# Gate rows of a gated linear attention spread over three groups of lanes, z in one fp32r pass, on eight cores

## What was changed

The gate rows (16 per direction, in high and low parts that are added) used to be taken from PSUM with the factor r, masked and given a bias row, and each z(h) was a plain float32 matmul of them with the `up` table. Now only 64 lanes are taken and masked; a float32 matmul with a table of ones (`spread_gate`) adds the parts and spreads the rows over three groups of lanes; ScalarE rounds them to fp32r (`ext_high`), and VectorE, with a sign per lane, leaves the high part in two groups and the low part in one. The `up` table is laid out in the same three groups, rounded by GpSimd and treated by VectorE with a sign of its own, so one fp32r pass gives z. The sums of squares move from k=2 to k=6 of the gate tile, z(0) from k=6 to k=9 of the first key tile with the spreading at k=4, z(1) from behind the second query tile to k=0 of the second key tile, and scores(0) from k=14 of that tile to behind it, with its blocks in another order. GpSimd makes own_x only after the sums of squares (`s_r_sums`).

```diff
@@ -114,6 +114,8 @@
 MID_F, MID_B = OWN - 1, T + OWN
 S_SCAN, S_EARLIER, S_CARRY = 0, T, T + HALF - OWN
 NSCAN = S_CARRY + 2 * P
+NEXT = P + T
+NGATE = P + 2 + HEADS * DK
 HALF_VALUES = AT * BLOCK
 VALUES = HALF_VALUES + 2 * TT * HEADS * OWN
 
...
@@ -254,10 +256,13 @@
         y_gla, y_att, y_gained = sb("y_gla", [P, PAIRS, OWN]), own_x[:, 0:PAIRS], own_x[:, PAIRS:KD]
         rows = sb("rows", [P, T])
 
+        with nc.sbuf_tensor("z_parts", [P, 6656], F32R) as z_parts:
+            pass
         work = sb("work", [P, 6656])
         stats = work[:, 6528:6560]
 
         act_hi, act_lo = act[:, 0], act[:, 1]
+        spread_ext = psum[:, 6:8].rearrange("p b c -> p (b c)")[:, 2 * T - NEXT:2 * T]
         idn, fold = const[:, C_IDN:C_IDN + P], const[:, C_FOLD:C_FOLD + P]
         av = vbuf[:, 0:2 * HALF_VALUES].rearrange("p (b s a e) -> p b s a e", b=2, s=AT, e=P)
         mix_hi, mix_lo = [mix_parts[:, HALF_VALUES + 1024 * n:HALF_VALUES + 1024 * (n + 1)].rearrange("p (s q) -> p s q", s=TT) for n in range(2)]
...
@@ -273,9 +278,13 @@
         decay = work[:, 1024:1024 + 2 * SPAN].rearrange("p (n s) -> p n s", s=SPAN)
         la = work[:, 2304:2304 + SPAN]
         kd = work[:, 2944:3200].rearrange("p (d b q) -> p d b q", d=2, q=OWN)
-        ext_b = work[:, 3200:3328]
-        ext, up = work[:, 3328:3840], work[:, 3840:4352]
-        gmask, gadd = work[:, 4352:4864], work[:, 4864:5376]
+        ext_parts, up_parts = z_parts[:, 3200:3200 + NEXT], z_parts[:, 3840:4352]
+        ext = work[:, 4352:4352 + NEXT]
+        ext_own, ext_all = ext[:, 0:P], ext[:, P:NEXT]
+        gate_tables = work[:, 4992:4992 + NGATE]
+        spread_rows, ext_sign, up_sign = gate_tables[:, 0:P], gate_tables[:, P:P + 1], gate_tables[:, P + 1:P + 2]
+        up = gate_tables[:, P + 2:NGATE]
+        gmask = work[0:OWN, 5888:6400]
         ke = work[:, 4352:4864]
         mix, mix_later = [work[:, 4864 + 256 * n:5120 + 256 * n].rearrange("p (s q) -> p s q", s=TT) for n in range(2)]
         grow = work[:, 5376:5632].rearrange("p (d b q) -> p d b q", d=2, q=OWN)
...
@@ -453,12 +464,15 @@
 
             pool.wait_ge(s_act_lo, QUARTER)
             pool.wait_ge(s_x_square, 2)
-            pool.dma_start(up, gate_up).then_inc(s_gate_tables, 16)
+            pool.dma_start(gate_tables, gate_up).then_inc(s_gate_tables, 16)
             pool.dma_start(gmask, gate_mask).then_inc(s_gate_tables, 16)
-            pool.dma_start(gadd, gate_add).then_inc(s_gate_tables, 16)
+            pool.dma_start(ext, gate_add).then_inc(s_gate_tables, 16)
             pool.dma_start(scan_t, scan_mask).then_inc(s_gate_tables, 16)
+            pool.wait_ge(s_gate_tables, 64)
+            nc.gpsimd.tensor_copy(up_parts, up).then_inc(s_up_hi, 1)
 
             pool.wait_ge(s_act_lo, KD)
+            pool.wait_ge(s_r_sums, 1)
             nc.gpsimd.tensor_tensor(own_x[:, :, :], act_hi[:, :, 0:OWN].bitcast(F32), act_lo[:, :, 0:OWN].bitcast(F32), ALU.add).then_inc(s_own_x, 1)
             for h in range(HEADS):
 
...
@@ -520,6 +534,11 @@
                 eng.wait_ge(s_tile_done, M_AV[b][-1] + 1)
                 for s in range(AT):
                     nc.scalar.activation(vbuf[:, HALF_VALUES * b + BLOCK * s:HALF_VALUES * b + BLOCK * (s + 1)], psum[:, s], ACT.Copy, scale=r_tok[:, s:s + 1]).then_inc(s_v_rows, 1)
+
+            def ext_high():
+
+                eng.wait_ge(s_ext_spread, 1)
+                nc.scalar.copy(ext_parts, spread_ext).then_inc(s_ext_hi, 1)
 
             def gate_logs(h):
 
...
@@ -611,6 +630,7 @@
             split(M_GK[0])
             root(r_all[:, :], s_inverse, 1, s_rms)
             value_rows(0)
+            ext_high()
             gate_logs(0)
             split(M_GK[1])
             gate_exps(0)
...
@@ -874,16 +894,18 @@
 
             def between(m, k):
 
-                if m == M_GATE and k == 2:
+                if m == M_GATE and k == 6:
                     sum_squares()
-                elif m == M_GK[0] and k == 6:
+                elif m == M_GK[0] and k == 4:
+                    spread_gate()
+                elif m == M_GK[0] and k == 9:
                     z(0)
+                elif m == M_GK[1] and k == 0:
+                    z(1)
                 elif m == M_GK[1] and k == 3:
                     turn(0)
                 elif m == M_GK[1] and k == 13:
                     z(2)
-                elif m == M_GK[1] and k == 14:
-                    scores(0)
                 elif m == M_GK[2] and k == 5:
                     scores(1)
                 elif m == M_GK[2] and k == 10:
...
@@ -912,8 +934,8 @@
 
             def after(m):
 
-                if m == M_GQ[1]:
-                    z(1)
+                if m == M_GK[1]:
+                    scores(0)
                 elif m == M_GR1[3]:
                     scores(3)
                 elif m == M_OG[2]:
...
@@ -1005,26 +1027,46 @@
                     last = nc.tensor.transpose(psum[:, bank_of(M_GV[b][0]), 256 + P * t:256 + P * (t + 1)], rows[:, P * t:P * (t + 1)], idn)
                 last.then_inc(s_turned, 1)
 
+            def spread_gate():
+                pe.wait_ge(s_ext, 1)
+                nc.tensor.matmul(psum[:, 7], spread_rows, ext_all, start=True, stop=True)
+                nc.tensor.matmul(psum[:, 6, T - P:T], spread_rows, ext_own, start=True, stop=True).then_inc(s_ext_spread, 1)
+
             def z(h):
-                pe.wait_ge(s_ext, 1)
+                pe.wait_ge(s_ext_parts, 1)
+                pe.wait_ge(s_up_parts, 1)
                 if h:
                     pe.wait_ge(s_la, h)
                 c = slice(DK * h, DK * (h + 1))
-                nc.tensor.matmul(psum[:, 7], up[:, c], ext, start=True, stop=True)
-                nc.tensor.matmul(psum[:, 6, P * h:P * (h + 1)], up[:, c], ext_b, start=True, stop=True).then_inc(s_z, 1)
+                nc.tensor.matmul(psum[:, 7], up_parts[:, c], ext_parts[:, P:NEXT], start=True, stop=True)
+                nc.tensor.matmul(psum[:, 6, P * h:P * (h + 1)], up_parts[:, c], ext_parts[:, 0:P], start=True, stop=True).then_inc(s_z, 1)
 
             def scores(h):
 
                 pe.wait_ge(s_decayed, 7 * (h + 1))
                 both = qd.rearrange("p d q -> p (d q)")
-                for b in range(2):
-                    c = HALF * b
-                    nc.tensor.matmul(psum[OWN:P, HEAD_BANKS[h], c:c + P], ke[:, c + OWN:c + P], both, start=True, stop=True)
-                    for d in range(2):
-                        nc.tensor.matmul(psum[0:OWN, HEAD_BANKS[h], c + OWN * d:c + OWN * (d + 1)], kd[:, d, b], qi[:, d], start=True, stop=True)
-                for c in (P, HALF + P):
-                    last = nc.tensor.matmul(psum[:, HEAD_BANKS[h], c:c + P], ke[:, c:c + P], both, start=True, stop=True)
-                last.then_inc(s_scores, 1)
+
+                def far_blocks():
+
+                    for c in (P, HALF + P):
+                        last = nc.tensor.matmul(psum[:, HEAD_BANKS[h], c:c + P], ke[:, c:c + P], both, start=True, stop=True)
+                    return last
+
+                def near_blocks():
+
+                    for b in range(2):
+                        c = HALF * b
+                        last = nc.tensor.matmul(psum[OWN:P, HEAD_BANKS[h], c:c + P], ke[:, c + OWN:c + P], both, start=True, stop=True)
+                        for d in range(2):
+                            last = nc.tensor.matmul(psum[0:OWN, HEAD_BANKS[h], c + OWN * d:c + OWN * (d + 1)], kd[:, d, b], qi[:, d], start=True, stop=True)
+                    return last
+
+                if h == 0:
+                    far_blocks()
+                    near_blocks().then_inc(s_scores, 1)
+                else:
+                    near_blocks()
+                    far_blocks().then_inc(s_scores, 1)
 
             def pair_a(a):
                 pe.wait_ge(s_ak_taken, a + 1)
...
@@ -1490,14 +1532,18 @@
             dve.wait_ge(s_r_twice, 1)
             link.mark(nc.vector.tensor_tensor(earlier_r, const[:, C_EARLIER:C_EARLIER + TT], r_twice, ALU.mult))
             link(nc.vector.tensor_tensor(later_r, const[:, C_LATER:C_LATER + TT], r_twice, ALU.mult))
+            dve.wait_ge(s_gate_tables, 64)
+            dve.wait_ge(s_up_hi, 1)
+            nc.vector.scalar_tensor_tensor(out=up_parts, in0=up_parts.bitcast(F32), scalar=up_sign, in1=up, op0=ALU.mult, op1=ALU.add).then_inc(s_up_parts, 1)
             dve.wait_ge(s_tile_done, M_GATE + 1)
-            dve.wait_ge(s_gate_tables, 64)
-            nc.vector.tensor_tensor(in_time(ext), stored(psum[:, bank_of(M_GATE)]), stored(r_bc), ALU.mult).then_inc(s_gate_taken, 1)
+            half = slice(0, OWN)
+            nc.vector.tensor_tensor(in_time(ext_all[half]), stored(psum[half, bank_of(M_GATE)]), stored(r_bc[half]), ALU.mult).then_inc(s_gate_taken, 1)
             dve.wait_ge(s_gate_taken, 1)
-            link(nc.vector.tensor_scalar(ext_b, ext[:, 0:P], const[:, C_BACK:C_BACK + 1],
```

(33 more changed lines are left out.)

## The program it belongs to

```python
h = rms_norm(x, norm1_g)                       # x: 512 x 2048, float32
proj = h @ w_in                                # ..., gdf and gdb are 16 columns each
def log_gate(down, up, bias):                  # down: 512 x 16, up: 16 x 512
    z = down @ up + bias
    return heads(log_sigmoid(z) / GLA_TAU)     # 4 heads of 128 columns
la_f = log_gate(gdf, gate_up_f, gate_bias_f)
la_b = log_gate(gdb, gate_up_b, gate_bias_b)
# k, q are scaled by exp of running sums of la, in both directions
```

## The kernel as it stood

| | before |
|---|---|
| median of 3 runs | 760.56 us (760.12 to 761.04) |
| the profiled execution | 761.04 us |
| its span, slowest core | 759.3 us |
| spans of the eight cores | 754.5 to 759.3 us |
| TensorE busy | 560.8 us (74%) |
| VectorE busy | 359.9 us (47%) |
| ScalarE busy | 139.4 us (18%) |
| GpSimd busy | 191.5 us (25%) |
| 30 us to 360 us | TensorE busy in nearly all of it |
| from 360 us on | the DMA engines busy, the rows of the tables being gathered |

### Profiler output for the unedited kernel

One profiled execution on the slowest core, in us unless ns is written; L12 is line 12 of the kernel. 1 busy time (PEld: TensorE's weight loads), 2 busy tenths in 40 slices (PEclk: granted clock), 3 DMA queues, 4 the chain that ended last, 5 costly groups with the idle time before them and its releaser, 6 DMA issues.

```text
span 759.3 us, 6725 instructions; the slowest of 8 cores (754.5 to 759.3 us)
## 1 busy us (share of the span) xinstructions
PE 560.8 (74%) x2634; PEld 301.1 (40%) x2634; DVE 359.9 (47%) x597; ACT 139.4 (18%) x184; POOL 191.5 (25%) x161
## 2 busy tenths in 40 slices
PE   5999999999999999999820555554555555564655
PEld 4876666696778869544300111111111111111111
DVE  3985677263124432455889863443333433333101
ACT  4844573331332111013100100000000000000101
POOL 0110011000001000004548385443445443434000
PEclk9999999999999999999955765556756555655799
DMA  8996755996977679997999999999999999999995
GB/s 256 338 342 213 257 167 203 312 351 215 338 245 249 233 234 337 340 346 254 325 337 343 344 339 330 344 341 345 331 337 342 338 343 327 338 345 342 344 326 221
DMA packets 32722, 231.85 MB, mean 305 GB/s; under 512 B 3681, under 2 KB 3825, under 8 KB 5041
## 3 DMA queue, kind: packets, MB, share of 16 engines
q0 software_dynamic: 19152, 137.37, 53.1%
q1 hardware_dynamic: 13250, 93.61, 36.3%
q10 hardware_dynamic: 288, 0.43, 0.2%
HBM read 230.87 MB, written 0.52 MB: 305 GB/s over the span
## 4 chain that ended last, share of the span: by engine, by line
PE 44%; another core or an unknown queue 18%; DVE 16%; DMA 13%; issue 4%; POOL 2%; ACT 2%; SPq 1%; DVEq 0%; POOLq 0%; ACTq 0%
PE psum L795 7%; DMA late<-peer_u,vbuf 6%; PE psum L1164 5%; DVE ring L1622 4%; DMA ring_more<-peer_v,vbuf 4%; DVE late L1622 4%; PE psum L735 4%; PE psum L817 3%; PE psum L737 3%; PE psum L736 3%; DMA ring<-x_t 3%; PE psum L806 2%; DVE ring_more L1622 2%; PE psum L767 2%
## 5 line engine op out<-in xcount | busy, mean ns | idle before, releaser
L1164 PE MATMUL psum<-ring,late 128*64 128x512 f32 x328 | 125.0, 908 | 125.3 <-DMA ring<-peer_v,vbuf 87.4
L1164 PEld LDWEIGHTS psum<-ring,late 128*64 128x64 f32 x328 | 27.4, 186 | 222.6 <-DMA ring<-peer_v,vbuf 137.3
L1622 DVE SCALAR_TENSOR_TENSOR late<-late 128x2048 f32<-128x2048 f32 x27 | 61.7, 2290 | 72.6 <-DMA late<-peer_u,vbuf 72.6
L490 POOL DMA_INDIRECT ring<-peer_v,vbuf x41 | 65.0, 1585 | 103.4 <-PE psum L1164 71.0
L1185 DVE TENSOR_TENSOR w_parts<-ring,w_parts 128x2048 fp32r<-128x2048 f32 x23 | 52.9, 2301 | 56.9 <-ACT w_parts L502 56.8
L1622 DVE SCALAR_TENSOR_TENSOR ring<-ring,late 128x2048 f32<-128x2048 f32 x23 | 52.5, 2291 | 57.3 <-DMA ring<-peer_u,vbuf 57.3
L1164 PE MATMUL psum<-ring_more,late 128*64 128x512 f32 x112 | 41.1, 878 | 27.9 <-DMA ring_more<-peer_v,vbuf 27.9
L696 ACT ACTIVATE vbuf<-vbuf 128x16 f32<-128x16 f32 x4 | 0.9, 217 | 296.9 <-DVE late L1622 271.2
L502 ACT CAST w_parts<-ring 128x2048 fp32r<-128x2048 f32 x24 | 45.7, 1903 | 50.3 <-PE psum L752 17.7
L735 PE MATMUL psum<-act,w_parts 128*128 128x512 f32 (+1 forms) x128 | 49.3, 385 | 0.0
L737 PE MATMUL psum<-act,w_parts 128*128 128x512 f32 (+1 forms) x128 | 46.5, 363 | 0.0
(11 more groups left out here) (255 smaller groups left out, 877.8 us busy)
## 6 DMA issues: line engine op xcount, KB each, us to landing
ring<-weights SPq DMA_DIRECT2D x68, 1024.0 KB, 12.2
late<-weights SPq DMA_DIRECT2D x7, 1024.0 KB, 11.4
ring<-x_tok SPq DMA_DIRECT2D x4, 1024.0 KB, 9.4
ring_more<-weights SPq DMA_DIRECT2D x4, 1024.0 KB, 15.7
ring<-x_t SPq DMA_DIRECT2D x3, 1024.0 KB, 19.4
ring<-weights SPq DMA_DIRECT2D x2, 512.0 KB, 9.3
ring<-gate_w SPq DMA_DIRECT2D x1, 1024.0 KB, 26.6
late<-sub_keys POOLq DMA_DIRECT2D x1, 1024.0 KB, 12.1
```

The lines of the kernel that those rows point to most:

```text
L490: pool.indirect_dma_start(buffer(n), None, peer_u if what == "u" else peer_v, bass.IndirectOffsetOnAxis(experts[:, r:r + 1], 0)).then_inc( ...
L1164: last = nc.tensor.matmul(psum[OWN * e:OWN * (e + 1), H_BANKS[i]], spread[:, b % 2, k], v_rows[:, BLOCK * c:BLOCK * (c + 1)], start=False, ...
L1622: nc.vector.scalar_tensor_tensor(out=row, in0=row, scalar=1.0, in1=n2, op0=ALU.mult, op1=ALU.mult, accum_out=dots[:, r:r + 1]).then_inc(s_ ...
```

## A guess before measuring

TensorE was taken to bound the stretch, unless a ScalarE and VectorE chain takes over. 0.7 us at z(0) plus 1.5 from z(2) and z(3), 2.2, less 0.5 for the clock, gave 1.7 us: 758.8 us, range 756.2 to 761.5.

## Timing with the edit

About level: a run takes 0.31% more time than it did.

The changed kernel is slower: 762.54 us median (761.19 to 764.09, 8 runs) against 760.52 us (759.95 to 761.28, 8 runs) on the same chip, a ratio of 1.0031 with a 95% interval of 1.0022 to 1.0040, about 2.3 us by the ratio and 2.0 us by the two medians. Forecast were 758.8 us and a range of 756.2 to 761.5.

A forecast was written before the change was run, and what follows sets the result against it.

The forecast's parts named there:

- 3.5 us from the idle time and the low clock: Gate tile: moving the sums to k=6 returns about 3.5 us of TensorE's 1.35 us idle time and slowed matmuls.
- z(0) ends near 62.7 us: First key tile: z(0) would end near 62.7 us instead of 63.4, counted as 0.7 us in the sum.
- The gate rows, forecast at 57.8 us: Ahead of the spreading: the chain of r starts hardly earlier, so the gate rows are ready near 57.8 us.
- the wait ahead of the spreading: TensorE reaches the spreading at 57.1 us and waits 0.7 us for the gate rows.
- The prices of the steps: Each z falls from 1.08 us to about 0.35, the spreading costs 1.08; four z return 2 us net.
- A wait at the first turned rows: After z(0): the ScalarE and VectorE chain ends near 80.1 us, TensorE arrives at 77.4 and waits 2.7 us.
- The 0.3 us of waiting: Kernel before, first turned rows: TensorE already waited 0.3 us for the chain's end at 80.8 us.
- z(2) and z(3) give 1.5 us: Past the first turned rows, z(2) and z(3) give 1.5 us more.
- 0.5 us for a clock that may fall after the new wait: After the new wait at the first turned rows: 0.5 us taken off the gain for a possibly falling clock.
- The way to the other side: Own x beside the reciprocal holds VectorE back 2.1 us, spreading waits nearly 3 us, clock falls: 762.3 us; slower 0.10.

## Afterwards

### Why the prediction was wrong

**The measured outcome.** The change costs 2.3 us (ratio 1.0031) because it feeds z(0) through three more steps, a float32 matmul of 1.34 us, a rounding of 0.69 us on ScalarE and one of 0.88 us on VectorE, then lets z(0) stand 1.8 us more behind the matmuls up to k=9, and puts z(1) behind a wait for the low part of the second key tile. On core 0 z(0) ended at 62.80 us instead of 60.75. From there a chain through ScalarE and VectorE leads with no room to the first turned rows, for which TensorE waited 2.2 us, after 1.7 us for the low part. With z(0) at k=7 and z(1) back behind the second query tile the changed kernel took the time of the one before (ratio 1.0000, 0.9988 to 1.0013), so the places of these two together are the loss against the kernel before. With z(0) at k=7 alone the ratio was still 1.0027, so most of the time came back with z(1). With z in one pass and no spreading at all, low parts left out, z(0) at k=6 and z(1) behind the second query tile, it was 3.6 us faster than before (0.9953). So the cheaper pass is real, and even in better places the spreading, with the later scores(0) that goes with it, uses up what the pass and the two moves of the sums and own x win.

**The step that failed: 3.5 us from the idle time and the low clock.** The prediction took from the slowest core of one execution an idle time of 1.35 us ahead of the sums of squares and 2 us lost at a granted clock of 0.55 to 0.59, and held them for the kernel's. On the seven other cores the idle time was 0.5 to 1.5 us and the clock stayed at 1.00 right after it; z(0) began at 59.1 to 60.2 us there, not at 62.2. The two moves that remove the idle time, made alone, brought 0.9 us (0.9988, 0.9978 to 0.9998), and 1.4 us on the average core. On core 3 they did bring the 3.5 us, but the time is that of the slowest of eight cores, and the other seven had no such loss to win back.

**z(0) ends near 62.7 us: right as an hour, wrong as a gain.** It ended at 62.80 us on core 0. But the prediction compared it with 63.4, the bad core, and called it 0.7 us gained, a term of its sum. Against the 60.75 us of core 0 it is 2.05 us lost. The gate rows, forecast at 57.8 us, were there at 57.7, and the wait ahead of the spreading was 0.4 us instead of 0.7. The prices of the steps were near too: 0.30 us for a pass (forecast 0.35) and 1.34 for the spreading (forecast 1.08), so 1.8 us net over four z on TensorE instead of 2.

**A wait at the first turned rows, as the chain from z(0) to them has no room: right.** 2.7 us were forecast, 2.2 us measured. With z(0) two steps earlier, the first rows came 1.1 us earlier. But they were forecast near 80.1 us, and TensorE turned them at 81.2 on core 0, though z(0) ended when it was forecast to; 0.84 us of that is the next step. The 0.3 us of waiting that the prediction read there in the kernel before were idle time of the queue that loads weights: TensorE's own matmuls did not wait at that place on any core.

**What was not seen: the low part of the second key tile.** VectorE makes it only after the running sums of head 0, and in the kernel before it was done 1.7 to 1.8 us ahead of need. With z(0) 2.05 us later on core 0, and TensorE at the tile 1.3 us earlier, mostly because z(1) no longer stood ahead of it, the tile had to wait 1.7 us for its low part, and z(1), now placed behind that wait, let ScalarE idle 0.84 us. On the average core the first logs were 1.4 us late, the first rows 2.3 us.

**z(2) and z(3) give 1.5 us: saved, but mostly lost again.** Each costs 0.78 us less, and from the first turned rows to the turned rows of the second own tiles near 119 us the delay of the average core falls from 2.3 to 1.05 us. Then TensorE waits 0.9 us on average for scores(3), where only one core in eight waited before (0.5 us), and the delay is 1.9 us again. So 0.4 us of the forecast 1.5 reach the end of the tile jobs. The sum had no term for that wait.

**0.5 us for a clock that may fall after the new wait: it fell on two of eight cores.** Behind the waits of 1.7 and 2.2 us the granted clock of core 3 went down in the second key tile, and from the first turned rows to z(2) it took 8.9 us where core 0 took 7.3; the same on core 5. The stretches of core 3 after:

```profile
82.00:84.00 2.00, 2.00 (x6) 1.52 (x6) 1.93 (x5) 0.56 (x1) 0.00 (x0) 0.50 1.01 311
84.00:86.00 2.00, 2.00 (x8) 1.58 (x7) 1.90 (x7) 0.00 (x0) 0.00 (x0) 0.69 1.04 336
```

**The way to the other side had the time (762.3 us against 762.54) but not the cause.** The chance given to a slower kernel was 0.10, and that its time was met is luck. The cause named was own x beside the reciprocal; the reciprocal took 3.38 us with and without it. With the sums of squares back at k=2 and own x not held for them, own x met the low part of a tile on three cores, which took 4.32 us instead of 2.29 on the worst of them, and the kernel took 1.0055 of the time before.

**What stays open.** With z(0) at k=7 alone the ratio was 1.0027, where 1.0015 was expected. The clock fell on three cores, the one that ended last among them, but what that costs in time was not isolated. z(1) back alone has no time that can be compared. The order of the blocks in scores(0) and its place behind the second key tile were not tried alone; the kernel with z(0) at k=7 and z(1) back keeps both and is level with the one before, so they are no large part of the 2.3 us. They can be part of the 3.6 us that separate it from the kernel with one pass and no spreading, which has neither.

### What to carry to other kernels

Before a wait or a clock of the profile goes into a sum, look at the same rows on all cores: here the slowest core had lost 2 us to a low clock that the other seven had not. When a cheaper operation needs preparation, price the time from its input to its output on the chain that it feeds, not the busy time of its engine: 0.78 us saved on each z was bought with 2 us of latency before the first one. And a small step set between the matmuls of a large tile waits for its place in that queue: moving z(0) and z(1), and nothing else, was worth 0.3%.

### What the runs showed of the hardware

The same gap on TensorE does not cost the same on every core: ahead of the sums, gaps of 0.5 to 1.5 us left seven cores at full clock and put one, with 1.4 us, at 0.55; behind the waits of 1.7 and 2.2 us ahead of the first turned rows the clock fell on two cores of eight. With z(0) at k=7 the wait of 1.7 us was only 0.3, and the clock fell on three. With z(1) back as well, the one wait left there, of 1.3 us, lowered it on none, and on core 6 a wait of 2.6 us for scores(3) left the clock at 1.00.

GpSimd and VectorE hold one another up by whole instructions, in both directions. In the changed kernel with the sums of squares back at k=2 and own x not held for them, VectorE's subtraction of 128x2048 took 4.32 us on core 4, where own x had started 0.2 us ahead of it, instead of 2.29. Where the subtraction was first, on core 5, it kept 2.29 us and the rounding of the table on GpSimd took 2.59 us instead of 0.61:

```profile
47.40 2.29 DVE L1226 TENSOR_TENSOR w_parts<-ring,w_parts 128x2048 fp32r<-128x2048 f32 x1 [1.74 <-ACT w_parts L515]
```

```profile
47.57 2.59 POOL L472 CAST z_parts<-work 128x512 fp32r<-128x512 f32 x1 [13.77 <-DMA work<-scan_mask]
```
